# Moving rotation passes, convolution pieces, seeds and the denominators' evacuation in a two-layer encoder kernel

### What does this kernel compute?

```python
# layer 0: dilated window attention, 15 heads of 64, 3 groups (dilation 1, 4, 16; radius 64)
h = rms_norm(x, g0)
q, k, v = split(h @ w_qkv)
q, k = rope(rms_norm(q)), rope(rms_norm(k))
for g in groups:                       # band of |j_q - j_k| <= 64 in each residue class
    p = exp(mask(q @ k.T / 8)); den = sum(p); o_g = (p / den) @ v; lse_g = log(den)
w = softmax(stack(lse))                # over the three groups
x = x + concat(o_g * w_g) @ w_o
x = x + relu(rms_norm(x) @ w_up)**2 @ w_down
# layer 1: gated short convolution
b, c, u = split(rms_norm(x) @ w_in)
u = c * u
y = u[t-1] * cw[0] + u[t] * cw[1] + u[t+1] * cw[2]
x = x + (b * y) @ w_out
x = x + relu(rms_norm(x) @ w_up)**2 @ w_down
return rms_norm(x, gf)
```

### What was edited?

In attention, the evacuation E of step k-2 comes ahead of the mask product M of step k-1 in the plan, and the rotation passes of units 5, 6 and 7 get places of their own. At the start, squares that GpSimd made in chunks 2 to 4 are made by ScalarE. In the convolution, the last pieces are done in pairs, pass by pass, at other places; `wout` opens six tiles with six of eight contractions each; seeds go to tiles 3 to 5 of chunk 0 and to even tiles of the later chunks but one; reloads of x wait for fewer gate products. Two norm applications in the input quads, and activation sums in the MLP, are made at other points of VectorE's order.

```diff
-SQ = {0: ["AADAADAA", "AAPAAPDA", "APADAPAD", "APADAPAD", "APADAPAD"],
+SQ = {0: ["AADAADAA", "AAPAAPDA", "AAADAAAD", "AAADAAAD", "AAADAAAD"],
...
-    last_rope = {0: (0, 2), 1: (2, 3), 2: (3, 4), 3: (4, 5)}
+
+    rope_steps = {4: {1: (0, 1), 2: (1, 2), 3: (2, 4), 4: (4, 5), 5: (5, 7), 6: (7, 8)}, 5: {0: (0, 3), 1: (3, 5), 2: (5, 7), 3: (7, 8)},
+                  6: {0: (0, 2), 1: (2, 3), 2: (3, 4), 3: (4, 5)}}
...
+        if k > 1:
+            yield ("E",) + steps[k - 2]
         if k:
             yield ("M",) + steps[k - 1]
-        if k > 1:
-            yield ("E",) + steps[k - 2]
...
-        if u == 6:
-            yield from ropes[7][last_rope[s][0]:last_rope[s][1]]
+        if u in rope_steps:
+            yield from dve[slice(*rope_steps[u].get(s, (0, 0)))]
         elif first <= s < first + m:
             yield from dve[(s - first) * len(dve) // m:(s - first + 1) * len(dve) // m]
...
+CONV_PAIRS = {(0, 0): 2, (0, 3): 4, (0, 7): 6}
...
-        seeds = {..., "wout": lambda tt, lo, oc: tt == 3 and oc % 2 == 0,
+        seeds = {..., "wout": lambda tt, lo, oc: 2 < oc < 6 if tt == 0 else oc % 2 == 0 and (tt, oc) != (2, 0),
...
-                for oc, cs in [(0, range(6)), (1, range(6)), (2, range(6)), (0, (6, 7)), (1, (6, 7)), (2, (6, 7))] * (tt == 0) + \
-                        [(oc, range(8)) for oc in range(3 if tt == 0 else 0, 8)]:
+                for oc, cs in ([(oc, range(6)) for oc in range(6)] + [(oc, (6, 7)) for oc in range(6)]) * (tt == 0) + \
+                        [(oc, range(8)) for oc in range(6 if tt == 0 else 0, 8)]:
...
-                    for x in every_tile[max(i + 1, seeded):i + 2] if i else every_tile[seeded:2]:
+                    for x in every_tile[max(i + 2, seeded):i + 3] if i else every_tile[seeded:3]:
...
-            for i in range(2, 6):
+            for oc in (3, 4):
+                seed_act(e, "wout", 0, 0, 512, oc)
+            for i in (2, 3):
                 conv_act(e, *conv_pieces(3)[i])
-            tiles_act("wout", 3, [(tt, tt, 0, 512) for tt in range(4)])
+            seed_act(e, "wout", 0, 0, 512, 5)
+            for i in (4, 5):
+                conv_act(e, *conv_pieces(3)[i])
+            tiles_act("wout", 3, [(tt, tt, 0, 512) for tt in range(4)], 6)
...
-                        if stage == "wout" and tt == 0 and oc in (1, 3, 5):
-                            for i in (oc + 1, oc + 2):
-                                for k in range(3):
-                                    conv_dve(e, *conv_pieces(3)[i], k)
+                        if stage == "wout" and (tt, oc) in CONV_PAIRS:
+                            for k in range(3):
+                                for i in (0, 1):
+                                    conv_dve(e, *conv_pieces(3)[CONV_PAIRS[tt, oc] + i], k)
...
-                        if k > 4:
+                        if k > 3:
                             a_sums(e, p2, 1)
                             a_sums(e, p2, 2)
...
-            conv_ops = [(*p, i) for ip in range(4) for p in conv_pieces(ip)[:2 if ip == 3 else 4] for i in range(3)]
+            conv_ops = [(*p, i) for ip in range(3) for p in conv_pieces(ip) for i in range(3)]
+            conv_ops += [(*p, i) for i in range(3) for p in conv_pieces(3)[:2]]
...
-                for ch in (6, 7):
-                    for part in (1, 2, 3):
-                        e.wait_ge(*at("z", ch, part))
+
+                for ch, part in [(), ((6, 2), (7, 2)), ((7, 3),), ((6, 3), (7, 3))][k]:
+                    e.wait_ge(*at("z", ch, part))
```

More of the change, by code:

```diff
@@ L649, in build @@
         plain = {0: [(2, 0, 512), (3, 0, 512)], 1: [(2, 0, 512), (3, 0, 256), (3, 256, 256)]}
-        seeds = {"wo": lambda tt, lo, oc: tt == 1 and oc % 2 == 0 or tt > 1 and oc not in (1, 3), "wout": lambda tt, lo, oc: tt == 3 and oc % 2 == 0,
+        seeds = {"wo": lambda tt, lo, oc: tt == 1 and oc % 2 == 0 or tt > 1 and oc not in (1, 3), "wout": lambda tt, lo, oc: 2 < oc < 6 if tt == 0 else oc % 2 == 0 and (tt, oc) != (2, 0),
                  0: lambda tt, lo, oc: True, 1: lambda tt, lo, oc: oc % 2 == 0}
@@ L1738, in quads_dve @@
                         weight_sum_2(e, q.w)
-                    if p2 and p2.kind == "up" and k > 4:
+                    if p2 and p2.kind == "up" and k > 3:
                         a_sums(e, p2, 3)
@@ L1764, in quads_dve @@
                     last_beside_dve(stage, k)
-            conv_ops = [(*p, i) for ip in range(4) for p in conv_pieces(ip)[:2 if ip == 3 else 4] for i in range(3)]
+            conv_ops = [(*p, i) for ip in range(3) for p in conv_pieces(ip) for i in range(3)]
+            conv_ops += [(*p, i) for i in range(3) for p in conv_pieces(3)[:2]]
             conv_first = {7: 0, 8: 3, 9: 6, 10: 9, 11: 12, 12: 12, 13: 12, 14: 15, 15: 18, 16: 21, 17: 24, 18: 24, 19: 24, 20: 27, 21: 30,
-                          22: 33, 23: 34, 24: 34, 25: 39, 26: 42}
+                          22: 33, 23: 35, 24: 36, 25: 39, 26: 42}
+            conv_late = {22: 1, 24: 3, 25: 3}
             def conv_some(lo, hi):
@@ L1776, in first_beside_dve @@
                 if k == 1:
-                    for c in CH[:2]:
+                    for c in CH[:3 if stage == "win" else 2]:
                         norm_apply_dve(e, gi, 3, c)
-                elif k == 2:
-                    for c in CH[5 if stage == "win" else 7:]:
-                        norm_apply_dve(e, gi, 3, c)
+                elif k == 2 and stage != "win":
+                    norm_apply_dve(e, gi, 3, CH[7])
             def beside_dve(stage, k):
@@ L1785, in beside_dve @@
                 if stage == "win" and k > 7:
-                    conv_some(min(conv_first[k - 1] + 2, conv_first[k]), conv_first[k])
+                    conv_some(min(conv_first[k - 1] + conv_late.get(k - 1, 2), conv_first[k]), conv_first[k])
             def last_beside_dve(stage, k):
@@ L1790, in last_beside_dve @@
                 if k == 1:
-                    for c in CH[2:5 if stage == "win" else 7]:
+                    for c in CH[3:] if stage == "win" else CH[2:7]:
                         norm_apply_dve(e, gi, 3, c)
@@ L1796, in last_beside_dve @@
                             h_sums_dve(e, gi, 1, j, i)
-                if stage != "win" and 3 < k < 7:
+                if stage != "win" and k in (3, 4):
                     for i in (1, 2, 3):
-                        a_sums(e, quads[stage][k - 4], i)
+                        a_sums(e, quads[stage][k - 3], i)
                 if stage == "win" and k > 6:
-                    conv_some(conv_first[k], min(conv_first[k] + (2 if k < 25 else 3), conv_first[k + 1]))
+                    conv_some(conv_first[k], min(conv_first[k] + conv_late.get(k, 2), conv_first[k + 1]))
             quads_dve(0)
@@ L1813, in vector @@
                                 h_sums_dve(e, 2, 0, j, i)
[L1814 to L1817, removed]
+                    if k == 1 and 3 < oc < 7:
+                        for c in CH[3 * oc - 12:3 * oc - 9]:
                             norm_apply_dve(e, 2, 2, c)
+                    if k == 1 and oc in (3, 7):
+                        weight_sums(e, weights["win", 0, win_parts[0][oc // 4]], "dve")
                 norm_pairs_dve(e, 2, tt)
```

### What did one profiled run look like?

The page is one execution under the profiler, slowest core; times in us unless marked ns, Lnnn a source line. Parts: engine busy times, 40 slices in busy tenths (PEclk is TensorE's granted clock), DMA queues, the critical chain, the costliest instruction groups (busy, mean ns, idle before and its releaser), DMA issues.

```text
span 1405.2 us, 24471 instructions; the slowest of 8 cores (1398.6 to 1405.2 us)
## 1 busy us (share of the span) xinstructions
PE 1337.5 (95%) x6730; PEld 623.0 (44%) x6730; DVE 989.0 (70%) x1631; ACT 758.1 (54%) x1287; POOL 86.5 (6%) x142
## 2 busy tenths in 40 slices
PE   5999998889999999999999999979999999999997
PEld 2545553334444444444444444434444444444445
DVE  3666557767877677676577688878777677676567
ACT  3556667688761552643757345425651642733765
POOL 3100000210000000000000000000000000000011
PEclk9999999879999999999999999999999999999998
DMA  9842343580022222222234222233022222222216
GB/s 256 199 115 77 116 84 97 149 242 16 1 37 41 45 46 46 46 46 46 45 91 105 42 50 46 39 67 120 16 46 46 45 38 41 44 45 46 46 31 240
DMA packets 28754, 105.19 MB, mean 75 GB/s; under 512 B 3800, under 2 KB 6096, under 8 KB 25424
## 3 DMA queue, kind: packets, MB, share of 16 engines
q0 software_dynamic: 16640, 58.89, 23.3%
q1 hardware_dynamic: 11440, 44.21, 9.6%
q10 hardware_dynamic: 544, 0.52, 0.1%
HBM read 131.96 MB, written 12.71 MB: 103 GB/s over the span
## 4 chain that ended last, share of the span: by engine, by line
PE 79%; DVE 9%; issue 6%; ACT 2%; DMA 2%; DVEq 1%; ACTq 0%; SPq 0%; POOLq 0%
PE psum L698 77%; PE psum L320 2%; DVE arena L370 2%; DVE arena L1479 2%; DVE arena L1176 1%; DMA arena<-wdn 1%; ACT arena L1232 1%; DVE psum L1479 1%; DVE arena L1202 1%; DVE arena L1180 1%; DVE arena L1118 1%; DVE arena L1050 1%; DMA arena<-xT 1%; DVE arena L1098 1%; DMA arena<-xs 0%
## 5 line engine op out<-in xcount | busy, mean ns | idle before, releaser
L698 PE MATMUL psum<-arena 128*128 128x512 bf16 (+6 forms) x6558 | 1303.9, 365 | 47.6 <-DVE arena L1479 10.1
L698 PEld LDWEIGHTS psum<-arena 128*128 128x128 bf16 (+2 forms) x6558 | 605.5, 101 | 743.3 <-issue 134.5
L1479 DVE TENSOR_TENSOR arena<-arena 128x512 bf16<-128x512 bf16 (+4 forms) x296 | 196.2, 679 | 31.5 <-ACT arena L1323 16.5
L1479 DVE TENSOR_TENSOR arena<-arena,psum 128x512 f32<-128x512 f32 (+1 forms) x248 | 173.5, 716 | 56.3 <-PE psum L698 53.0
L1437 ACT ACTIVATE psum<-psum 128x512 f32<-128x512 f32 x144 | 83.8, 582 | 230.3 <-DVE arena L1479 164.4
L1479 DVE TENSOR_TENSOR psum<-arena,psum 128x512 f32<-128x512 f32 x144 | 100.1, 695 | 153.2 <-PE psum L698 153.0
L1396 ACT ACTIVATE arena<-psum 128x512 bf16<-128x512 f32 x192 | 114.1, 594 | 76.3 <-PE psum L698 76.3
L1454 ACT COPY arena<-psum 128x512 f32<-128x512 f32 x144 | 84.4, 586 | 106.9 <-PE psum L698 106.3
L1232 ACT CAST arena<-psum 128x512 bf16<-128x512 f32 (+2 forms) x124 | 81.1, 670 | 57.7 <-PE psum L698 51.6
L329 ACT ACTIVATE arena<-arena 128x512 bf16<-128x512 f32 (+1 forms) x148 | 81.9, 591 | 48.3 <-DVE arena L1050 33.6
L370 DVE SCALAR_TENSOR_TENSOR arena<-arena 128x512 bf16<-128x512 f32 (+1 forms) x136 | 90.8, 729 | 16.7 <-ACT arena L365 16.7
(11 more groups left out here) (56 smaller groups left out, 539.7 us busy)
## 6 DMA issues: line engine op xcount, KB each, us to landing
arena<-wup POOLq DMA_DIRECT2D x32, 512.0 KB, 5.2
arena<-wdn POOLq DMA_DIRECT2D x32, 512.0 KB, 5.1
arena<-xT SPq DMA_DIRECT2D x8, 1024.0 KB, 23.9
arena<-arena SPq DMA_DIRECT2D x32, 256.0 KB, 3.8
arena<-scr SPq DMA_DIRECT2D x30, 256.0 KB, 4.0
arena<-xT POOLq DMA_DIRECT2D x6, 1024.0 KB, 12.4
arena<-win POOLq DMA_DIRECT2D x12, 512.0 KB, 5.1
outT<-arena SPq DMA_DIRECT2D x12, 512.0 KB, 4.3
```

Source lines behind the costliest of these rows:

```text
L698: return e.matmul(out, lhsT=l, rhs=r, start=first, stop=last, skip_group_check=True)
L1479: e.tensor_tensor(out=out, in0=in0, in1=in1, op=op).then_inc(*up(*key))
```

### What were the times without the change?

| what | value |
|---|---|
| median of 3 runs | 1407.65 us (1406.7 to 1407.97) |
| profiled execution | 1406.78 us, span of its slowest core 1405.2 us |
| TensorE matmul busy | 1337.5 us, 95% |
| VectorE busy | 989.0 us, 70% |
| ScalarE busy | 758.1 us, 54% |
| GpSimd busy | 86.5 us, 6% |
| granted TensorE clock, mean of a core | 0.983 to 0.988 |
| one rotation pass of VectorE, in the chain at 268.84 us | 1.22 us |

### Did it help?

Change in run time: -1.0%.

The changed kernel took 1393.12 us (median of 4 runs, 1391.73 to 1394.18) against 1407.81 us before on the same chip: a ratio of 0.9898, interval 0.9878 to 0.9917. The medians differ by 14.7 us. The median before is over four runs, one of which, at 1431.6 us, was in the chip's slower state and is left out of the ratio; without it the median is 1407.65 us. The profiled execution's slowest core spanned 1390.8 us, where it had been 1405.2 us.

The account below looks back on a forecast made before the run. TensorE, busy 95% of the span, was taken to set the time. Attention waits 3, clock 1, convolution 4.5, squares and sums 0.5, less 0.5 us, gave 8.5 us: 1399.2 us, range 1391.5 to 1406.5.

Parts of the forecast that it names:

- The term for the convolution: End of the gated convolution: less TensorE idling for last gate products and an add behind reloaded x; 4.5 us gained.
- I take 4.5 of these 7 us: End of the convolution: 4.5 us regained of TensorE's waits, 4.5 us for gate products and 2.5 us for an add.
- six opened tiles, the seeds and the earlier reloads: Convolution's end: six tiles start before the last two channels, seeds replace three adds, first reload waits less; for 4.5 us.
- Rotations: End of attention: earlier passes take 2.4 us from the wait before unit 6's scores, 1.2 us from unit 5's; taken as 3 us.
- The clock at the end of attention: End of attention: little of the slow clock returns, as a piece bound by ScalarE comes below; 1 us gained.
- Denominators in front of the mask product: Attention: changes only VectorE's order, both done before the next output product, projections cover them; 0, perhaps 0.5 us lost.
- The feared 10 us: Attention: later mask product makes some 32 masked steps wait 0.3 us each and lowers the clock; 10 us lost, slower 0.09.
- that case: Strongest way to slower: masked attention steps wait on TensorE, 10 us lost against 8.5 gained, 1410 us; slower 0.09.
- The small terms: Layer 0's norm squares moved from GpSimd to ScalarE, and activation sums one quad sooner; 0.5 us gained.

### Why was the prediction right in direction and too small?

**Where TensorE could be given time back.** The prediction looked for the gain where TensorE idled, at the end of attention and at the end of the convolution, and forecast 8.5 us; the kernel became 14.7 us faster (1393.12 us, ratio 0.9898, interval 0.9878 to 0.9917). The direction and the place at the convolution's end were right; attention gave next to nothing.

**The main cause.** The gate products of the convolution's last two channels are ready sooner, because VectorE makes them in pairs and at earlier places. One piece alone took 2.59 us, since each of its three operations needs the one just before; in pairs it is 1.93 us. The first two start 3.8 us after the last input quad's closing products began, before 7.2, since an older piece's last passes are done sooner, and the next pair stands ahead of the first add. The first two products ended 7.7 and 8.3 us after that point, before 9.9 and 12.5, and the last two at 22.1 and 22.7, before 29.3 and 31.9. The stretch from there to layer 1's MLP took 65.1 us instead of 75.5. With the edits of the convolution's end alone, put on the kernel before, the time was 1396.45 us against 1408.29. With the first two pieces put back, one by one and at their old places (and three tiles opened), it was 1402.39 us, TensorE's waits for gate products of 4.5 us came back and the stretch took 71.9 us; with the six later pieces alone put back it was 1401.47 us and 71.3 us. That the schedule of the pieces is the cause is shown; how it divides between pairs and places is not, as no run changed one alone.

**The term for the convolution was mis-sized: 4.5 us forecast, 10.4 measured.** What it had too small was "I take 4.5 of these 7 us", and it left the clock out. The waits for gate products and for the add on reloaded x went from 4.5 and 2.5 us to 0.7 and nothing; all idle time of TensorE in the stretch fell by 7.0 us, from 8.7 to 1.7, and not by 4.5. Behind the waits TensorE had run at a lower granted clock, 0.94 and 0.95 in two windows of 30 us and 0.63 and 0.69 in the 10 us from the second wait on; now it is 1.00. That shortfall was 3.4 us of the stretch, which the prediction had counted for attention and not here, and 7.0 and 3.4 make up the 10.4. The low clock came with the waits: with the first pieces put back it was again 0.92 and 0.90. The Trainium skill (TensorE: Matmul & The Clock Gate, "HAM oscillation — how this bites in real kernels") tells of a kernel whose TensorE is throttled anew at every wait for data, so that each next block of matmuls starts at the slower clock. Behind the first two waits, 2.3 and 2.2 us with one matmul between them, this case's trace agrees, on all eight cores; behind the third, of 2.4 to 2.8 us, the clock fell on five cores and stayed at 1.00 on the other three.

**It named the wrong edit.** The prediction credited six opened tiles, the seeds and the earlier reloads. With three tiles instead of six the kernel took 1393.34 us and the stretch 65.0 us: the six tiles are worth nothing once the products are early. With reload waits and seeds as before the stretch took 1.6 us longer; the wait for reloaded x had mostly been a wait for late gate products. What carries the rest is the order of the pieces on VectorE, which it passed over.

**Rotations: right where it looked, and given back behind it.** It forecast 3 us from earlier rotation passes. Unit 6's first scores did come 3.7 us sooner after unit 5's. But unit 7's came 4.6 us later after unit 6's. Rotated sooner, unit 6 let GpSimd start its loads of x 3.0 us ahead of the transfers that spread unit 7's normalisation factors, instead of 0.1; those landed after a median of 10.6 us instead of 5.1, and VectorE stood 7.8 us for them. With the x loads held until the spread had landed, that stretch took 13.5 us instead of 18.8 and the kernel 1389.45 us, 3.7 less. The step that failed: it followed VectorE and TensorE, and not what the freed tiles let the transfers do. The Trainium skill (DMA: Bandwidth & Descriptors, "Issuing engines are not separate DMA queues") says that transfers started by different engines run on the same 16 DMA engines and interleave; the trace agrees, as the spread's time went from 3.9 us with the loads held back to 10.6 behind them. How many loads were issued ahead goes with that time: the second transfer landed after 4.1 to 6.3 us behind one load of 512 KB on seven cores before (8.5 on the eighth), and after 9.0 to 13.3 behind two to four on the cores of the changed kernel. Why so much is not settled by these runs.

**The clock at the end of attention: more than forecast, and spent.** It expected 1 us from a better clock. From 240 to 320 us the granted clock rose from 0.81 to 0.87, some 4.8 us by the estimate 80 x 0.06, but TensorE's idle time in it rose by 4.5 us, from 14.4 to 18.8, with the new wait. So this term was too small, and the whole of attention's end still gained little: from unit 5's first scores to layer 0's MLP it took 114.7 us instead of 116.2. What the better clock is worth by itself no run shows.

**Denominators in front of the mask product.** It forecast nothing, perhaps 0.5 us lost. The steps of units 0 to 3 took 1.8 us more (132.1 us instead of 130.3); in two kernels with the old order they took 130.3 and 130.4 us, in seven with the new one 132.1 to 133.5. TensorE's idle time in them rose from 3.1 to 4.8 us on the average core. That is the only edit that acts on these steps directly, but no run changed it by itself, so the size stands and the cause is argued. The feared 10 us did not come about: 1.8 us is far from it. (Its 1410 us for that case is a slip of the sum, too; 10 us lost against 8.5 gained is about 1409.)

**The small terms.** It gave 0.5 us to the squares at the start and the activation sums. The start was 2.1 us shorter in this pair of traces, but over all kernels it took 71.7 to 73.1 us with the new squares and 73.3 and 74.1 with the old, about 1.2 us between the means. Norm applications and weight sums at other places made the first two input quads 1.6 us shorter (11.7 us in all seven kernels that have them, 13.3 and 13.1 in the two that have not), which the prediction did not name, and the two MLPs are 1.5 us shorter together. These small terms were forecast at 0.5 and came to some 4 us; no run made any of them alone. All that isn't the convolution's end is worth 3.3 us together (1396.45 to 1393.12 us), gains and losses in attention included.

### What carries over to other kernels?

When an engine makes several short chains whose operations each need the last one, interleave two chains: here that cut a piece from 2.59 to 1.93 us, and with the pieces at earlier places the consumer's waits for them fell from 4.5 to 0.7 us. Size a wait of TensorE with the low clock behind it, read in the same windows. And when an engine off the path gets faster, list which transfers its results let go: one of them can stand in front of a small transfer on which the path depends, and a wait that holds it back can pay: here the loads started some 8 us later and the kernel became 3.7 us faster.

### What did the runs show of the hardware?

- Two operations of VectorE where the second needs the first (128x512, float32) started 0.85 us apart, and the gate product 1.13 us after the second (929.85 to 930.98), though each takes 0.69 to 0.75 us. Independent ones followed each other after some 0.66 us (two in 1.41 us, ends included). So waiting for the operation just before cost about 0.2 us. The gate product also waits for four more semaphores, all signalled by then; the chain shows them 0.07 us apart, which makes up the other 0.3 us. The Trainium skill (VectorE: DVE Perf Modes, "The DRAIN you can't avoid") reports eight copies that took the same 13.88 us with a semaphore after each and with one after the last only; here the next operation also waits for the result, and starts 0.2 us later than one that doesn't.
- Two transfers of 256 KB landed after a median of 3.9 us when the large loads were held back, 5.1 us when these had been issued 0.1 us before, and 10.6 us when they had been issued 3.0 us before.
- Two waits of TensorE of 2.3 and 2.2 us with a single matmul between them were followed by 10 us at a granted clock of 0.63 and 0.69. The clock fell behind these two on all eight cores. Behind a single wait of 2.4 to 2.8 us it fell on five and stayed at 1.00 on three.
- Kernels that are the same up to unit 0's first scores reached them after 71.7 to 73.1 us. A difference of 1 to 2 us between whole times says little until it is found in the stretch that was changed.
